# A hybrid pooling and state-space layer on eight cores: table halves ahead of gate pieces, and taps laid at the end of a quad

## The diff under test

In each tile of the projection the ET halves are formed before the gate's pieces, behind w_lo. In the quads `lay_taps(q - 1)` moves, for all q but the first and the last, from before E's second half is evicted to behind it, behind the units' evictions and behind `load_et(q + 3)`, and ahead of `load_x`. Nothing is computed in another way.

```diff
@@ ScalarE, in each quad
                     units_out(STRIP_AT[q], FILL_BEFORE[q + 1])
                     first_lane(q + 1)
-                    lay_taps(q - 1)
                     e_evict(q + 1, 1)
                 else:
                     own_states(q)
                     units_out(FILL_BEFORE[q], STRIP_AT[q])
-                    if q > 0:
+                    if q == NQ - 1:
                         lay_taps(q - 1)
                     if q + 1 < NQ:
                         first_lane(q + 1)
@@
                     units_out(STRIP_AT[q], FILL_BEFORE[q + 1])
                 if q + 3 < NQ:
                     load_et(q + 3)
+                if 0 < q < NQ - 1:
+                    lay_taps(q - 1)
                 if q in (0, 2):
                     load_x(q // 2 + 2)
@@ VectorE, in each tile of the projection
                 w_lo(t, w_raw2, w_hi2, w_lo2)
+                for _ in range(halves_at.get(t, 0)):
+                    et_half_form(formed)
+                    formed += 1
                 for n in range(2 * (t - GATE_T0), 2 * (t - GATE_T0) + 2):
                     if 0 <= n < GATE_PIECES:
                         gate_piece(n)
-                for _ in range(halves_at.get(t, 0)):
-                    et_half_form(formed)
-                    formed += 1
```

## The program it belongs to

```python
h = _rmsnorm(x, norm_g) * (1.0 + scale[:, None]) + shift[:, None]
uc_ssm = hc @ in_w[:, POOL_WIDTH:MIX_WIDTH]      # context tokens
proj = h @ in_w
u_pool, u_ssm, z = proj split at POOL_WIDTH, MIX_WIDTH
pool_out = _pool_mix(grid of u_pool, pool_w, pool_scale)
hs_f, hs_b = _s5_scan(u_ssm, ..., reverse=False / True)
y = jax.nn.gelu(readout(hs_f) + readout(hs_b) + d_skip * u_ssm)
y1, y2 = jnp.split(y @ glu_w + glu_b, 2, axis=-1)
branch = concat([pool_out, y1 * sigmoid(y2)]) * jax.nn.silu(z)
x = _rmsnorm(x + gate[:, None] * (branch @ out_w), final_g)
```

## The kernel as it stood

| | |
|---|---|
| time, median of 3 runs | 747.8 us (743.16 to 758.13) |
| the profiled execution's own time | 744.47 us |
| its span, slowest core | 742.7 us |
| busy: TensorE, VectorE, ScalarE, GpSimd | 595.5, 470.2, 238.6, 286.4 us |
| chain that ended last, by engine | TensorE 36%, DMA 24%, VectorE 23% |
| HBM traffic over the span | 235 GB/s |

### Profiler output for the unedited kernel

How to read it: one execution, slowest core, us unless ns; L and a number is a source line. 1 busy time by engine, 2 the same in 40 slices (tenths; PEclk the granted TensorE clock), 3 DMA queues, 4 the chain that set the end, 5 groups by cost and what they waited for, 6 DMA issues and landing times.

```text
span 742.7 us, 12109 instructions; the slowest of 8 cores (727.1 to 742.7 us)
## 1 busy us (share of the span) xinstructions
PE 595.5 (80%) x4776; PEld 396.2 (53%) x4776; DVE 470.2 (63%) x727; ACT 238.6 (32%) x472; POOL 286.4 (39%) x425
## 2 busy tenths in 40 slices
PE   1645488689888888999896957688967978999994
PEld 0111155455577677888675535577546767454441
DVE  6989983848151146777884995498895997700104
ACT  2670354435372101101101213544354632410201
POOL 1001746658498500111235998848342341000000
PEclk9985589899999999999999997899998998999998
DMA  7999988769704778888779899685996983399981
GB/s 197 330 328 302 329 278 260 210 205 253 244 1 91 188 196 208 268 237 247 226 218 297 240 321 290 198 269 174 296 318 171 304 309 90 83 287 248 346 316 56
DMA packets 74963, 175.01 MB, mean 236 GB/s; under 512 B 8693, under 2 KB 29429, under 8 KB 74009
## 3 DMA queue, kind: packets, MB, share of 16 engines
q1 hardware_dynamic: 55194, 138.45, 63.4%
q10 hardware_dynamic: 14688, 20.39, 8.8%
q0 software_dynamic: 5024, 15.41, 6.0%
HBM read 152.12 MB, written 22.09 MB: 235 GB/s over the span
## 4 chain that ended last, share of the span: by engine, by line
PE 36%; DMA 24%; DVE 23%; issue 5%; POOL 5%; ACT 4%; SPq 3%; ACTq 1%; DVEq 0%; POOLq 0%
DMA gate_w<-in_ada_gate 10%; PE ps L694 6%; PE ps L682 4%; DMA X<-u_scr 4%; PE ps L731 4%; PE ps L525 4%; PE ps L526 3%; PE ps L527 3%; PE ps L647 3%; SPq L370 2%; POOL hz L1654 2%; DMA ada_buf<-in_ada_mod 2%; PE ps L657 2%; PE ps L835 2%; DMA pd_scr<-pdif 2%
## 5 line engine op out<-in xcount | busy, mean ns | idle before, releaser
L525 PE MATMUL ps<-h,w_hi 128*128 128x512 f32 (+1 forms) x384 | 145.7, 379 | 28.2 <-DVE h L1378 14.1
L526 PE MATMUL ps<-h,w_hi 128*128 128x512 f32 (+1 forms) x384 | 140.3, 365 | 0.0
L527 PE MATMUL ps<-h,w_lo 128*128 128x512 f32 (+1 forms) x384 | 139.6, 364 | 0.0
L525 PEld LDWEIGHTS ps<-h,w_hi 128*128 128x128 f32 x384 | 74.7, 194 | 60.8 <-issue 28.9
L527 PEld LDWEIGHTS ps<-h,w_lo 128*128 128x128 f32 x384 | 74.5, 194 | 11.9
L526 PEld LDWEIGHTS ps<-h,w_hi 128*128 128x128 f32 x384 | 75.0, 195 | 10.7
L731 PE MATMUL ps<-X,E 128*128 128x160 f32 x256 | 46.4, 344 | 27.8 <-issue 18.0
L871 ACT ACTIVATE w_hi<-w_raw 128x512 fp32r<-128x512 f32 (+1 forms) x32 | 22.0, 690 | 128.1 <-DMA w_raw<-in_w_ssm 114.0
L559 PE MATMUL ps<-ada_buf,cs 128*2 128x256 f32 x512 | 45.9, 463 | 20.3 <-DMA ada_buf<-in_ada_mod 16.5
L731 PEld LDWEIGHTS ps<-X,E 128*128 128x128 f32 x256 | 43.7, 224 | 34.1 <-issue 22.6
L647 PE MATMUL ps<-w,h_own 128*128 128x512 f32 x128 | 59.6, 607 | 1.2 <-DMA w<-in_w_z 1.2
(11 more groups left out here) (272 smaller groups left out, 1115.4 us busy)
## 6 DMA issues: line engine op xcount, KB each, us to landing
ada_buf<-in_ada_mod SPq DMA_DIRECT2D x64, 512.0 KB, 8.7
gate_w<-in_ada_gate SPq DMA_DIRECT2D x32, 512.0 KB, 5.7
w<-in_w_z SPq DMA_DIRECT2D x32, 512.0 KB, 8.9
w<-in_out_w SPq DMA_DIRECT2D x32, 512.0 KB, 9.9
x_in<-in_xT SPq DMA_DIRECT2D x8, 1280.0 KB, 19.0
et_scr<-et_out POOLq DMA_DIRECT2D x32, 256.0 KB, 5.8
ET<-et_scr ACTq DMA_DIRECT2D x16, 512.0 KB, 10.3
w<-in_w_pool SPq DMA_DIRECT2D x16, 512.0 KB, 7.1
```

The source lines that it names most:

```text
L525: pe.matmul(dst, wh, ah, start=start, stop=False, skip_group_check=True)
L526: pe.matmul(dst, wh, al, start=False, stop=False, skip_group_check=True)
L527: return pe.matmul(dst, wl, ah, start=False, stop=stop, skip_group_check=True)
```

## A guess before measuring

The prediction put TensorE's waits behind the tap store on the path, limited by nearly full DMA engines: 20 us from the quads less 10, plus 1 from the projection, 11 us off 747.8, gave 737 us, range 726 to 747.

## Timing with the edit

New time over old: 1.0235, so slower.

The changed kernel is slower: 1.0235 times the kernel before, 95% interval 1.018 to 1.0291. The median of all its four runs is 771.82 us (757.43 to 776.83), that of the kernel before beside them 745.48 us (740.67 to 758.13); two of the four runs fell in the slower state that any program on eight cores shows now and then, and the ratio leaves such runs out. It rests on the other two, and its interval leaves open whether the loss is over 2%. The profiled execution took 757.43 us, its slowest core, core 6 as before, 755.6 us.

What follows compares the result with a forecast made beforehand.

Steps and rivals of the forecast that it cites:

- 1 to 2 us from the projection: Second projection: halves formed ahead of the gate pieces bring the next tile's w_lo earlier; 1 to 2 us gained, 1 counted.
- 15.5 us of waiting and 4.6 us of slower products lie on the path: Quads: TensorE's state products stand behind E, held by the tap store; 15.5 us of waits and 4.6 us slower matmuls go.
- the 20 us: Quads: full gain expected if nothing waits for the tap store, 15.5 us of waiting plus about 4.6 us of slower products.
- The taps' load goes ahead of X's load: Quads where X is already late by 6.43 us: the taps' load now precedes X's in the queue.
- the way to the other side: Early quads: DMA engines set the pace, X lands some 4 us later in four quads; 16 us against 12 gained, 752 us.
- the 10 us taken back: Quads: 10 of 20 us gain withdrawn, since DMA engines were 0.9 busy or more and X goes behind the taps' load.

## Looking back

### Why the prediction was wrong

The changed kernel took 1.0235 times as long as the kernel before, where 11 us less were forecast. The main cause is that ScalarE issues the taps' load at the end of a late quad, behind its other work: the load lands too late for the readout behind quad 9 (TensorE's mean wait 0.2 us before, 4.6 us after), and pushes back the load of X that it now precedes (3.9 us before, 7.2 us after). From quad 7 to quad 15 this cost 11.8 us in the mean of the cores, more than the 4 us won ahead of quad 7; the ratio stands for 17.5 us, and not all of that is settled, as told below. With the laying of quads 5 to 14 put back alone the kernel took 0.9984 of the time of before; with only the projection's order changed, 0.9955; with only the taps' place changed, 1.0119. With the taps behind X's load and those of quad 8 laid early again it took 0.9972.

- **"1 to 2 us from the projection": the mechanism is right, the term too small.** Quad 0 began 3.7 us earlier with this part alone. The last gate piece came 1.7 us later, the last w_lo 3.0 us earlier: in the tile of the last gate piece two halves are formed ahead of it, in time that VectorE otherwise spent in part waiting for gate weights, and no longer behind it, ahead of the next w_lo. They are 2.2 us each. Of the 3.7 us TensorE waited 1.7 us less from 200 us to quad 0, 1.1 us of it for w_lo (9.8 us against 10.9 us, mean), much as forecast; the other 2.0 us are shorter busy time, at a mean granted clock of 0.989 against 0.974 from 205 to 395 us. That part stood in no term. Quad 0 began at 390.9 to 397.0 us in the six kernels with this order and at 398.7 and 400.4 us in the two without.

- **"15.5 us of waiting and 4.6 us of slower products lie on the path": this step failed.** It was read from core 6, the slowest, and such waits stood on that core alone. On the seven others the state products waited 0 us behind E in the early quads, and TensorE stood for the weights of z (one of the other projections, done between the quads' products) instead, 10.0 to 14.8 us a core (1.2 us on core 6). Core 0 of the kernel before, in the stretch of the two waits of core 6:

```profile
441.95 2.34 PE L731 MATMUL ps<-X,E 128*128 128x160 f32 x16
...
463.53 6.74 PE L647 MATMUL ps<-w,h_own 128*128 128x512 f32 x8 [11.74 <-DMA w<-in_w_z]
```

Core 6 lost to the tap store what the others lost to the weights. From quad 0 to quad 4 the eight took 64 to 69 us, core 6 the 69. With the tap store's wait taken away by the change the mean was 65.5 us against 65.8 us, and core 6 took 67.2 us. The DMA engines were 0.96 busy from 435 to 475 us before, and 0.97 after; the weights of z were waited for as long as before (10.6 and 9.7 us, mean, to 480 us), and waits for E came back in another way (1.2 and 4.3 us), told below. The prediction saw the full DMA engines and took back half of the 20 us; nearly all had to go. That the full DMA engines set the pace there fits these numbers; no run lightened their load.

- **"The taps' load goes ahead of X's load": seen, but priced only in the way to the other side, at 752 us, and else one of the reasons for the 10 us taken back.** It happened. From 495 to 610 us the median time of X from issue to landing lay at 9.3 to 11.6 us on the eight cores before, and at 12.4 to 14.5 us after: some 3 us later. The wait for X grew by 3.3 us in all, not by the 16 us of that way. With X put ahead of the taps again the wait for X fell to 0.6 us. So its place in the queue is shown to cost. The Trainium skill, page "DMA: Bandwidth & Descriptors", section "Two DMAs through the same engine are not ordered", says that descriptors of one queue start in order on a DMA engine. By that rule a load put ahead delays the start of the next, and the landing times agree.

- **Not seen at all: the taps have a reader with a date.** The readout behind quad 9 reads the taps of quads 4 to 7, and quad 8 lays the last of them. Moved from that quad's middle to its end, they were issued 6.9 us ahead of the time TensorE was free for the readout, on core 2, and 19.5 us ahead of the readout before. On the six cores that waited the readout began 12 to 17 us behind the issue. The prediction asked only what the moved wait had held up, not what the moved transfer feeds; this term was left out of the sum and of the way to the other side. With these taps laid early again, and nothing else, the wait was 0 on all cores. The old place has little room too: with it one core of the kernel before waited 1.7 us, and with the laying of quads 5 to 14 put back two cores waited 7.2 and 1.5 us, 20 to 23 us behind the issue.

- **The sum of the two is not the whole time.** The mean core lost 10.4 us, the slowest core of the profiled runs 12.9 us, and the ratio stands for 17.5 us. In the profiled run of the changed kernel cores 6 and 7 had a granted clock of 0.79 and 0.78 from 526 to 688 us, and took some 10 us longer than the others behind quad 15; the six others, at 0.91 to 0.94, lost 9.8 us in the mean against the same cores before. In the other run that the ratio counts the slowest core had 0.869 over its span. With the taps' place alone changed the waits for taps and X were longer still (8.3 and 9.6 us), but the lowest clock of any core was 0.83 from 560 to 640 us and 0.96 from 640 to 730 us (0.79 and 0.85 with the whole change), and the kernel came to 1.0119. The kernel before had cores at 0.78 to 0.82 in some of its own runs. So the waits are shown to cost over 1%, some 10 us, and to end when both orders are mended. The rest came on cores with the low clock. Whether the new order also brings that clock, or it was chance in two runs, stays open.

### What to carry to other kernels

Before an in-order list is rearranged to free the engine from a wait, look at both ends of what moves: who is held up by it now, and when its own reader needs it, less the time a transfer takes under load (here 12 to 17 us for 256 KB on the cores that waited, and up to 25 us in one kernel). A stall on the slowest core is a gain only if the other cores show it too; if they lose the same time to another transfer in the same stretch, the wait taken away can come back under another name, as it did here where the DMA engines were 0.96 busy. Two transfers in one queue can each be the late one: curing one alone made the wait for the other longer (taps 4.6 to 12.5 us, X 7.2 to 10.7 us), and only both together brought the time back.

### What the runs showed of the hardware

A DMA issue by ScalarE in the changed kernel, 0.3 to 0.7 us as a rule, took 5.69 us for X at 439.08 us on core 6 and 4.4 to 5.9 us on six other cores, right behind the laying of taps in quad 2. While it stood, the eviction of E behind it waited as well, and on core 6 TensorE stood 6.08 us for E. In the mean TensorE's wait for E from 395 to 480 us rose from 1.2 to 4.3 us with the change; with X issued ahead of the taps it was 1.5 us, though the issue of ET behind the taps then took 1.9 to 6.7 us on six cores. The Trainium skill, page "DMA: Bandwidth & Descriptors", section "Issuing engines are not separate DMA queues", says that the transfers started by ScalarE, SyncE and GpSimd run on the same sixteen DMA engines and interleave. No run here shows which of the transfers in flight the long issue stood behind, and what limits the issue itself wasn't tried.

Behind waits of 3.3 and 6.7 us the sixteen state products of core 6 took 4.1 and 4.3 us in the changed kernel, at a granted clock of 0.57 and 0.56, and 2.34 us at 1.00 without a wait ahead of them at 458.96 us. In the kernel before they took 4.6 us behind 8.72 and 6.80 us, at 0.50, the lower of TensorE's two levels (1.2 and 2.4 GHz). So a wait can cost 2 us more than itself. It needn't: behind 3.0 us on core 2 of the changed kernel they took 2.44 us, and on core 0, in quad 14, they took 4.55 us behind 0.73 us.
